# A decoder step on one core: modulation chunks and the output gate moved into the recurrent core, weights laid out in long runs

**Profile.** The page is one execution under the profiler, slowest core; times in us unless marked ns, Lnnn a source line. Parts: engine busy times, 40 slices in busy tenths (PEclk is TensorE's granted clock), DMA queues, the critical chain, the costliest instruction groups (busy, mean ns, idle before and its releaser), DMA issues.

```text
span 2291.4 us, 32737 instructions
## 1 busy us (share of the span) xinstructions
PE 1821.7 (80%) x12233; PEld 1054.5 (46%) x12234; DVE 702.6 (31%) x1780; ACT 305.6 (13%) x639; POOL 343.0 (15%) x429
## 2 busy tenths in 40 slices
PE   3698868858788988787689998997677789887784
PEld 3354445434444554344355655554434455454442
DVE  0101033461132333222530344442811323331135
ACT  0012120111101111000011222221101011111110
POOL 2000000002221222222000112120012222222220
PEclk9799866769998999898779899997789999998997
DMA  9888813259999999997742458896669999999986
GB/s 314 294 288 292 299 57 110 78 218 376 409 392 369 384 409 406 374 386 302 273 139 67 152 174 286 278 283 203 243 232 410 407 384 397 407 404 378 410 320 212
DMA packets 243015, 676.93 MB, mean 295 GB/s; under 512 B 29135, under 2 KB 45647, under 8 KB 241124
## 3 DMA queue, kind: packets, MB, share of 16 engines
q1 hardware_dynamic: 191888, 570.21, 66.2%
q10 hardware_dynamic: 26980, 59.64, 7.9%
q0 software_dynamic: 24048, 45.71, 5.5%
HBM read 652.86 MB, written 48.25 MB: 306 GB/s over the span
## 4 chain that ended last, share of the span: by engine, by line
DMA 34%; PE 31%; DVE 6%; SPq 4%; issue 3%; ACT 1%; ACTq 0%; POOLq 0%; DVEq 0%; POOL 0%
DMA ring<-in_exp_w_up 26%; PE bank L2139 9%; PE bank L1913 5%; DMA work<-u_d,work 5%; PE bank L2151 4%; PE bank L2371 2%; SPq L612 2%; PE bank L2304 2%; PE bank L2359 2%; PE bank L2131 2%; DMA ring<-in_cache_k 1%; SPq L602 1%; PE bank L2112 1%; PE bank L2393 1%; DVE u L1706 1%
## 5 line engine op out<-in xcount | busy, mean ns | idle before, releaser
L2139 PE MATMUL bank<-ring,work 128*64 128x256 f32 x4096 | 522.6, 412 | 157.0 <-DMA ring<-in_exp_w_up 154.4
L2139 PEld LDWEIGHTS bank<-ring,work 128*64 128x64 f32 x4096 | 338.1, 148 | 310.4 <-issue 146.5
L1913 PE MATMUL bank<-ring,uT 128*128 128x512 f32 (+1 forms) x896 | 263.3, 509 | 13.1 <-DMA ring<-in_gla_w_in 9.0
L2151 PE MATMUL bank<-ring,work 128*64 128x512 f32 x1032 | 253.0, 611 | 1.3 <-DVE work L1634 1.0
L713 POOL DMA_INDIRECT work<-u_d,work x128 | 130.6, 1021 | 653.3 <-DVE work L1600 372.1
L1913 PEld LDWEIGHTS bank<-ring,uT 128*128 128x128 f32 (+1 forms) x896 | 121.6, 171 | 149.0 <-issue 119.6
L1600 DVE COPY work<-work 128x1 int32<-128x1 int32 (+1 forms) x128 | 19.5, 153 | 536.2 <-ACT work L1081 535.3
L720 POOL DMA_INDIRECT pair_d<-work x128 | 132.8, 1037 | 293.7 <-DVE work L1604 282.9
L2131 PE MATMUL bank<-ident,work 128*128 128x128 f32 x516 | 97.5, 312 | 57.5 <-DMA work<-u_d,work 57.4
L1081 ACT ACTIVATE work<-bank 128x128 f32<-128x128 f32 x128 | 35.5, 278 | 668.5 <-PE bank L2139 668.5
L2131 PEld LDWEIGHTS bank<-ident,work 128*128 128x128 f32 x516 | 72.4, 209 | 110.2 <-issue 55.8
(11 more groups left out here) (341 smaller groups left out, 1737.7 us busy)
## 6 DMA issues: line engine op xcount, KB each, us to landing
ring<-in_exp_w_gate SPq DMA_DIRECT2D x128, 1024.0 KB, 15.7
ring<-in_exp_w_up SPq DMA_DIRECT2D x128, 1024.0 KB, 17.7
ring<-in_exp_w_down SPq DMA_DIRECT2D x128, 1024.0 KB, 13.3
ring<-in_ada_w SPq DMA_DIRECT2D x24, 2048.0 KB, 16.7
ring<-in_cache_k SPq DMA_DIRECT2D x128, 256.0 KB, 4.3
ring<-in_cache_v SPq DMA_DIRECT2D x128, 256.0 KB, 5.4
ring<-in_gla_w_in SPq DMA_DIRECT2D x6, 2048.0 KB
ring<-in_kv_w_mod SPq DMA_DIRECT2D x4, 2048.0 KB, 15.1
```

Source lines behind the costliest of these rows:

```text
L1913: ins = mm(out, uT[:, c, t0:t0 + r], ring_pair(unit)[:, c, cols], start=(c == 0), stop=(c == KT - 1), skip_group_check=(t == ST))
L2139: ins = mm(psum[s][64 * c:64 * c + 64, 0:2 * P].rearrange("p (a n) -> p a n", a=2), xT[:, s, j * P + 64 * half:j * P + 64 * half + 64], gu ...
L2151: ins = mm(psum[3 + s][64 * c:64 * c + 64, :], hT[:, s, 64 * f:64 * f + 64], w[:, f, c * 512:(c + 1) * 512], start=(f == 0), stop=(f == 1) ...
```

**Timings so far.**

| | before |
|---|---|
| median of 3 plain runs | 2285.35 us (2283.11 to 2286.82) |
| profiled execution | 2292.87 us, span 2291.4 us |
| TensorE busy | 1821.7 us (80%), mean granted clock 0.888 |
| DVE, ACT, POOL busy | 702.6, 305.6, 343.0 us |
| HBM read, written | 652.86 MB, 48.25 MB |
| SP's load queue | 191888 packets, 570.21 MB, 66.2% of 16 engines' span |
| chain that ended last | DMA 34%, of it the up weights 26% of the span; TensorE 31% |

**Reference program.**

```python
mod = (silu_c @ W['ada_w'][l] + W['ada_b'][l])[:, None, :]
sh_a, sc_a, g_a, sh_m, sc_m, g_m = jnp.split(mod, 6, axis=-1)
u = x * (1 + sc_a) + sh_a
out = gla(u) if l == 0 else fox(u)                 # GLA in layer 0, attention in layer 1
x = layer_norm(ALPHA * x + (1 + g_a) * out)
u = x * (1 + sc_m) + sh_m
x = layer_norm(ALPHA * x + (1 + g_m) * moe(u))     # 64 experts, 8 chosen for each row, one shared
```

**Modification.** Three things change together. First, `laid_out()` hands the weights to the device in other arrays: each 512-column chunk of a linear weight as 128 runs of 16 KB, and each expert as 128 rows of 24 KB, in which gate and up (16 KB) and down (8 KB) lie one behind the other. Gate and up come with one DMA of 2 MB, down with one of 1 MB; an overflow block loads all 24 KB at once. Second, only four modulation chunks stay ahead of the first modulation, and `spread_rows` on TensorE (a selecting matmul) with `take_rows` on DVE bring their rows to mshift and mscale without DRAM. Two chunks follow each of the first four `w_in` chunks. The gate chunks 4 and 5 of `w_in` (`gate_product`) and the other 16 modulation chunks are put between the steps of the recurrent core: five in each prompt tile, two and four in the sample tile. The chunks' stores go to POOL's queue. The sum over a chunk less the cumulated value is now one matmul (`after64`), so that ACT takes its exponential from the bank. Silu of the gate follows later, in the sample tile. The output projection's tile 0 goes ahead of the third transposed tile. Third, the gather for expert e + 3 is issued in step e (three at the start). Banks 2 and 5 change roles for all of this.

```diff
-FIRST_ADA = 10
-ADA_AFTER = [3] * 6
+FIRST_ADA = 4
+ADA_DIRECT = 4
+GLA_FIRST = 4
+ADA_AFTER = [2] * GLA_FIRST
+ADA_IN_TILE = 5
+ADA_IN_SAMPLE = ADA_N - FIRST_ADA - sum(ADA_AFTER) - 2 * ADA_IN_TILE
...
+def by_partition(w, width):
+    w = w.reshape(-1, P, KT, w.shape[-1])
+    n = w.shape[-1] // width
+    chunks = w[..., :n * width].reshape(w.shape[0], P, KT, n, width).transpose(0, 3, 1, 2, 4)
+    return np.ascontiguousarray(chunks).reshape(w.shape[0] * n, P, KT * width)
...
+    halves = [inputs[name].reshape(2, NE, 2, P, 4, FE).transpose(0, 1, 3, 2, 4, 5).reshape(2, NE, P, UNIT)
+              for name in ("exp_w_gate", "exp_w_up")]
+    halves.append(inputs["exp_w_down"].reshape(2, NE, 2, P, D).transpose(0, 1, 3, 2, 4).reshape(2, NE, P, UNIT))
+    arrays["exp_w"] = np.concatenate(halves, axis=-1)
...
+            for j in range(GLA_FIRST, W_IN_N // 512):
+                wr.at(2 * (j - GLA_FIRST))
+                wr.take(("w_in", j), 2, last_use(lin, ("w_in", j, 2)))
+            for n in range(ada, ADA_N):
+                wr.at(4 + 2 * ((n - ada) % 2))
+                wr.take(("ada", n), 2, last_use(adas, n))
+            wr.at(0)
...
-                for n, name in enumerate(("exp_w_gate", "exp_w_up")):
-                    w = W[name][l, ds(e, 1)].rearrange("o (h p j) n -> p (o h) (j n)", h=2, j=4)
-                    sp.dma_start(ring[:, 3 * s + n, :].rearrange("p (h m) -> p h m", h=2), w)\
-                      .then_inc(unit_full[3 * s + n], 16)
+                sp.dma_start(ring[:, 3 * s:3 * s + 2, :].rearrange("p a n -> p (a n)"),
+                             W["exp_w"][l, ds(e, 1)].rearrange("o p n -> p (o n)")[:, 0:2 * UNIT])\
+                  .then_inc(unit_full[3 * s], 16)
...
+            triangle(after64[:, :], ALU.is_ge, -1, [[-1, P]], 1)
+            triangle(after8[:, :], ALU.is_ge, -1, [[-1, 64]], 1)
...
+            for i in range(4):
+                run.do(pool.memset(row_of[32 * i:32 * i + 1, i, :], 1.0))
+                run.run(pool.memset(rows_of[32 * i:32 * i + 32, i, :, :], 1.0))
+                triangle(rows_of[32 * i:32 * i + 32, i, :, :], ALU.is_equal, -1, [[-1, DB], [0, DT]], 1)
...
-                        pool.wait_ge(sem("xi_ready"), e + (base + 3))
-                        gather((s + 2) % 3, sem(f"xg_full{(s + 2) % 3}"))
+                        pool.wait_ge(sem("xT_full"), e + (base + 1))
+                        pool.wait_ge(sem("xi_ready"), e + (base + 4))
+                        gather(s, sem(f"xg_full{s}"))
...
+            turned_tile("gla_o", 0)
+            turned_tile("gla_o", 1)
             u_ready(act, "gla_o", 2)
-            turned("gla_o")
             load_gate(0)
             load_modulation(1, 0, "m")
+            turned_tile("gla_o", 2)
...
+            def take_rows(n):
+                dve.wait_ge(sem("row_full"), n + 1)
+                dst, cols = (mshift, mscale)[n // 2], slice(n % 2 * 512, n % 2 * 512 + 512)
+                run.do(dve.tensor_copy(dst[:, 0, cols], psum[6][:, :]))
+                run.do(dve.tensor_copy(dst[0:DB * DT, 1, cols], psum[7][0:DB * DT, :]))
...
+            def spread_rows(n):
+                wait(pe, "ada_added", n + 1)
+                if n:
+                    pe.wait_ge(sem("row_taken"), n)
+                for i in range(4):
+                    cols = slice(i * P, (i + 1) * P)
+                    mm(psum[6][:, cols], row_of[:, i, :], ada_out[:, n % 4, :], start=True, stop=True)
+                    ins = mm(psum[7][0:DB * DT, cols], rows_of[:, i, :, :].rearrange("p b j -> p (b j)"),
+                             ada_out[:, n % 4, :], start=True, stop=True)
+                ins.then_inc(sem("row_full"), 1)
...
+            ada(1)
+            pe.wait_ge(sem("consts_ready"), 2)
+            for n in range(2, FIRST_ADA):
+                spread_rows(n - 2)
                 ada(n)
...
                 ins.then_inc(signal("dec_full"), 1)
+                gate_product(GLA_FIRST, t)
                 wait(pe, "qd_ready", t + 1)
...
                 ins.then_inc(signal("kdT_full"), 1)
+                ada(next(ada_left))
...
                 ins.then_inc(signal("att_full"), 1)
+                ada(next(ada_left))
...
                         ins.then_inc(signal("upd_full"), 1)
+                        ada(next(ada_left))
+                    gate_product(GLA_FIRST + 1, t)
+                    ada(next(ada_left))
```

More of the change, by code:

```diff
@@ L406, in hybrid_trunk_step @@
         turn = BankRing(sem, "turn", [3, 4], turn_jobs)
-        adas = BankRing(sem, "ada", [5, 6], range(ADA_N))
+        alone = [n for n in range(ADA_N) if not FIRST_ADA <= n < FIRST_ADA + sum(ADA_AFTER)]
+        adas = BankRing(sem, "ada", [2, 6], range(ADA_N), {n: 0 for n in alone})
         def last_use(ring_of_banks, job):
-            n, b = divmod(ring_of_banks.at[job], len(ring_of_banks.banks))
-            return (ring_of_banks.full[b], n + 1)
+            n, k = ring_of_banks.at[job]
+            return (ring_of_banks.full[k], n + 1)
         wr = WeightRing()
@@ L661, in _ @@
             pool.wait_ge(sem("lf_loaded"), 16)
-            for m in (upto, before, upto64, same64, upto8, same8, later, ones, group64, group8):
+            for m in (upto, before, upto64, after64, upto8, after8, later, ones, group64, group8):
                 run.do(pool.memset(m[:, :], 1.0))
@@ L914, in _ @@
                .then_inc(signal("cT_ready"), 1)
-            for n in range(4):
-                store_ada(n)
             turn.wait_full(act, ("lf",))
@@ L1636, in one @@
                         rows_returned(e - 1, (s + 2) % 3)
-                for e in range(2):
+                for e in range(3):
                     rows_wanted(e, e)
@@ L2058, in _, with output @@
                         ins.then_inc(signal("upd_full"), 1)
-            wait(pe, "sup_ready", DB)
-            turn_stage("gla_o")
-            projection("gla_wo")
+                        if b == 0:
+                            gate_product(GLA_FIRST + 1, t)
+                        elif sample_ada(b):
+                            ada(next(ada_left))
+            adas.wait_drained(pe, ADA_N - 1)
+            wait(pe, "sup_ready", DB)
+            lin.wait_drained(pe, ("w_in", GLA_FIRST + 1, 2))
+            units = [weights_landed(pe, ("gla_wo", j)) for j in range(2)]
+            def output(t):
+                turn.wait_drained(pe, ("gla_o", t, 1))
+                for j in range(2):
+                    product(("gla_wo", j, t), t, units[j])
+            turn_tile("gla_o", 0)
+            turn_tile("gla_o", 1)
+            output(0)
+            turn_tile("gla_o", 2)
+            output(1)
+            output(2)
             def moe_front(l):
@@ L2157, in experts @@
                 base = l * NE
-                loads = [[wr.items[(kind, l, s)][1] for s in range(3)] for kind in ("gate", "up", "down")]
+                loads = [[wr.items[(kind, l, s)][1] for s in range(3)] for kind in ("gate_up", "down")]
                 def rows(e, s, i, fresh=False):
```

303 lines of the change are left out of this document (176 added, 127 removed).

**Predicted.** Transfers were taken to bound the expert stages, TensorE the head, with the recurrent core half empty. Head -87, expert weights -62 and ramp -12 sum to -161 us: 2285 to 2124 us, range 2085 to 2205 us.

**Outcome.** Faster: a run takes 4.4% less time than it did.

The changed kernel took 2187.14 us (median of 4 runs, 2172.88 to 2192.53), against 2285.8 us of the kernel before measured beside it: ratio 0.956, interval 0.9512 to 0.9609. Measured again with the last group of experiments it took 2178.56 us, ratio 0.9536 (0.9504 to 0.9569). The forecast was 2124 us in a range of 2085 to 2205 us: faster, as forecast, by some 100 us instead of 161, and above the 2085 to 2160 us that the forecast gave for its own mechanism.

The account below looks back on a forecast made before the run.

Parts of the forecast that it names:

- two rivals: Weight stream at its ceiling (2198 us, chance 0.12) and core without holes (2166 us, chance 0.12), both inside the range.
- The head: All before the experts: core starts 105 us earlier, grows 22, first residual waits 4 less; -87 us in sum.
- the long runs are worth nothing here: GLA input projection: its twelve 2.1 MB weight loads, 60 us in all, stay hidden at the old rate also.
- The core's +22: Recurrent core: 64.3 us of added TensorE work partly fills idle holes, lengthening it by 22 us.
- The second rival: Recurrent core: no fitting holes, or a chunk's load is late; costs +64 instead of +22, 2166 us; chance 0.12.
- the +64 of a core without holes: Recurrent core: upper bound where moved chunks use no idle TensorE time, adding 64 us instead of 22.
- the -62 for the expert weights: Both expert stages: longer weight runs cut engine time from 40.5 to 37.7 ns a kB, saving 62 us.
- The ramp: First steps of each expert stage: earlier gathers, three at once at the start, gain 6 us a layer, -12.
- the gathers cost nothing: Expert loop: gathers landing in 8.4 to 14.3 us stay hidden under 8.54 us steps, given the earlier issue.
- the third rival: Expert stages: gathers starve behind 16 KB packets, landing in 23 us, 10.2 us a step; 2327 us, slower; chance 0.08.
- The loop: Expert stages: gather landing plus 7.8 us, spread over two steps before the change and three after.
- The first rival: Expert stages: weight stream at its ceiling or long runs cut to 4 KB, pace unchanged, 2198 us; chance 0.12.

Follow-up runs that it names:

- e11_after_again: The changed kernel itself, unedited, measured again beside the last group of experiments: 2178.56 us, ratio 0.9536 to the kernel before.
- e6_linear2: The changed kernel with the chunks of all linear weights back in runs of 2 KB, expert weights as changed: 2186.19 us, ratio 0.9571.
- e1_runs4: The changed kernel with the expert weights back in runs of 4 KB, all else as changed: 2205.77 us, ratio 0.9679.
- e12_gather_undone: The changed kernel with the gather for expert e + 2 issued in step e behind its gate matmuls, as before the change: 2227.68 us, ratio 0.9738.
- e3_runs_only: The kernel before with only the expert weights in runs of 16 and 8 KB, gathers issued as before: 2293.69 us, ratio 1.0055.
- e2_runs2: The changed kernel with the expert weights in runs of 2 KB, all else as changed: 2257.69 us, ratio 0.9909.
- e7_ada3: The changed kernel with three modulation chunks behind each of the first four projection chunks, `gla_wo` loads behind the last chunk: 2177.73 us, ratio 0.9535.
- e10_wo_last_states4: The changed kernel with the `gla_wo` loads behind the last modulation chunk and cached states in runs of 4 KB: 2181.37 us, ratio 0.9536.

**Why the forecast was right in direction and 60 us too low.**

**The time fell inside the stated range by luck.** The range reached to 2205 us because two rivals were taken in; neither came true, and 2187 us lies 27 us above the forecast's own bound of 2160 us.

**The head held in the main**, -72 us for a forecast of -87 (-78 us in e11_after_again). The projection starts at 76.47 us (forecast 75): the spreading waited for POOL's constants until 40.97 us (forecast 40). That the first chunk would run at 15.90 us "whatever the loads do" was wrong: it ran at 26.25 us, behind ACT's issue of `w_a`, and at 14.67 us with 2 KB chunks (e6_linear2). The constants came later still, but they too were 4.6 us earlier there, so that "the long runs are worth nothing here" was wrong by that much. From the projection to the core it is 101.0 us instead of 96.1 us: the first product took 20.56 us at a mean granted clock of 0.85 instead of 17.61 us, which is its time at the full clock (four of the six products before took 19.06 to 20.28 us), and the last log-decay was waited for 5.92 instead of 3.5 us. The first residual's wait fell from 22.91 us to 19.03 us, -3.9 for a forecast of -4.

**The core's +22 was mis-sized in one tile.** Tiles 0 and 1 took 78.0 us (forecast 80), the sample tile 83.2 us and 77.5 us in the two executions (forecast 74). The second rival named the place, a late load, but not its load: states, not chunks, and not the +64 of a core without holes.

**The step that failed is the -62 for the expert weights**, 27.6 us in its place (1110.5 to 1083.0, e1_runs4 against after; 31.3 us against e11_after_again). Two factors of it were too large. First, 40.5 ns a kB was the mean of a whole stage, with its slower stretches, and 37.4 ns came from a transfer that ran alone; in the same stretch the change is 40.1 to 38.1 ns, and of these 4.9% only 3.2% come through in time, since more of the queues' work overlapped on the engines with the shorter runs (shares of SP's and POOL's queues sum to 1.024 with 4 KB runs, to 1.008 with long ones). A step gained 0.28 us instead of 0.55. Second, the 9.09 us a step was a mean over load-paced steps (8.94 us) and steps with shared-expert matmuls, where TensorE itself takes up to 13.3 us and gains nothing: 27.6 / 0.28 is 97 steps, not 113, and the traces have 91 waits for expert weights after and 95 in e1_runs4. (The count is rough: from 4 to 2 KB the same division gives 116 steps, with 99 waits.)

**The ramp** gained 3.0 us in layer 0 (46.38 to 43.39 us for the first six steps) and 4.3 us in layer 1 instead of 6 each, where the loads take over one step earlier; e11_after_again gained 4.7 and 7.5 us, so the -12 is not refuted.

**That the gathers cost nothing was right only as the forecast put it, with the earlier issue.** The landing, 8.1 us, came out just under its lower bound (8.4 us, one weight packet ahead of each gather packet). Without the earlier issue the kernel is 49 us slower (e12_gather_undone), and long runs alone lose (e3_runs_only), so the third rival's mechanism is real, with another size. The loop was drawn too short: landing + 7.8 us for two steps gives 7.9 us a step at 8.0 us, the trace has 17.3 us for two. Missing are 1.5 us, most of it the down product behind the wait, 2.84 us instead of 1.94 us, and the transposes, 1.12 us instead of 0.75 us. The Trainium skill (DMA: Bandwidth & Descriptors, Queues, rings and completion order) has an engine take a whole packet, typically some 9 to 17 descriptors, from one queue at a turn. The prediction set 9 weight runs ahead of each of a gather's five packets; beside 16 KB runs that estimate gives 5 x 9 x 0.61 = 27 us, and the trace has 8.1 us in all. If all five go in one turn, an estimate from the same figure is 1.5 to 2.8 us beside 4 KB runs and 5.5 to 10.4 us beside 16 KB runs, on top of the 3.2 us of a lone gather; the traces have 3.0 and 4.9 us. So the prediction's count is out, and whether the Trainium skill's figure holds stays open. By the runs alone, weight packets four times as long delayed a gather by 1.9 us (6.2 to 8.1 us), near the 5 x 0.45 us of one weight run ahead of each packet; that count is rough too, since from 2 to 4 KB the landing grew by 0.1 us (6.1 to 6.2 us), where the same count gives 0.4 us.

**The first rival, a stream at its ceiling, is out**: in the twelve steps of the comparison the engines moved 420 GB/s after and 407 GB/s with 4 KB runs. The Trainium skill's 358 GB/s a core (HBM Reference, Specifications) is a core's share when both cores of a domain stream. The same section puts a core that streams alone at about 425 GB/s, and the trace of this kernel, which runs on one core, agrees with that; the prediction read the share as a ceiling.

**What stood at nothing cost 7.1 us between the layers.** 5.3 of them lie in the prompt attention. Its windows before, after and in e2_runs2:

```profile
1286.40:1324.64 38.24, 34.17 (x137) 22.72 (x137) 20.73 (x74) 13.85 (x50) 0.00 (x0) 0.74 0.50 165
```

```profile
1196.85:1240.38 43.53, 41.55 (x136) 28.11 (x137) 21.35 (x74) 13.85 (x50) 0.00 (x0) 0.56 0.44 145
```

```profile
1227.50:1265.74 38.24, 34.18 (x136) 22.73 (x136) 20.71 (x74) 13.83 (x50) 0.00 (x0) 0.74 0.49 165
```

The same instructions take longer because the mean granted clock is 0.56 instead of 0.74 (last but two column). In either trace it starts at the full level (2.4 GHz), behind a projection during which TensorE had no gap (busy for 10.00 of 10.00 us up to 1286 us before), and falls to half (1.2 GHz): 18.6 us into the stretch before, some 5 us into it after (first two windows before, the others after):

```profile
1300.00:1305.00 5.00, 3.89 (x21) 2.58 (x21) 3.44 (x13) 2.51 (x10) 0.00 (x0) 1.00 0.98 321
1305.00:1310.00 5.00, 5.00 (x17) 3.25 (x17) 2.11 (x8) 1.35 (x6) 0.00 (x0) 0.50 0.87 327
...
1200.00:1205.00 5.00, 5.00 (x21) 3.63 (x22) 3.27 (x11) 2.50 (x11) 0.00 (x0) 0.70 0.96 312
1205.00:1210.00 5.00, 5.00 (x17) 3.25 (x17) 2.68 (x9) 1.08 (x5) 0.00 (x0) 0.50 0.63 209
```

Why it falls when it does is open: over the stretch it was 0.55 or 0.56 in nine traces of this study and 0.70 to 0.74 in before, e1_runs4, e2_runs2, e3_runs_only and e7_ada3, whose attention is the same code, and no run here varies it alone.

**What to carry to other kernels.**

Price a longer run in the stretch where it will run, per packet and in steps that really wait for the load; a rate from a lone transfer set against a stage's mean doubled the gain here. When one limit is lowered, compute the loop of the next one (here the gather over two steps, 8.65 us against 8.63 us) with the durations that follow a wait: two edits that are worth -9 us and +11 us alone were worth -36 us together. And work moved into a half-empty stage brings its loads along: judge the stage's DMA share after the move (0.32 before and 0.73 after in the sample tile), not before it. Last, a longer run in one queue can hold up an engine that issues loads on another: ask what that engine has to do next (ACT and the first chunk, 11.6 us).

**What the runs showed of the hardware that was not expected.**

- A packet's fixed cost was the same from 2 to 4 KB and from 4 KB to 16 and 8 KB: 9 ns in step time, at 96, 48 and 16 packets an engine (some 14 and 12 ns in engine time).
- A state load of 0.5 MB beside some 15 MB of weight loads landed in 9.9 to 11.4 us (medians) in nine traces, with 1 KB or 4 KB packets of its own, beside 16 KB or 2 KB packets (7.1 us in a tenth, e10_wo_last_states4); beside 6.5 MB it took 4.7 and 4.8 us, and 4.4 us before, without such loads. In these traces the size of the packets mattered less than the bytes queued.
- The waits for these loads were 8.0 to 17.8 us in six executions of the same code.
- ACT's issue of one small load (`w_a`) took 16.7 to 17.4 us in all eleven traces with modulation chunks in 16 KB runs, and 4.4 to 4.9 us in the three with 2 KB runs.
- The prompt attention took 38.2 us at a mean granted clock of 0.74 and 43.6 us at 0.56, by the same instructions; what decides it stays open.
